# The recurrence's output with tokens on partitions, its squares summed along the free axis, turned by DMA

**Profile.** One profiled execution on the slowest core, in us unless ns is written; L12 is line 12 of the kernel. 1 busy time (PEld: TensorE's weight loads), 2 busy tenths in 40 slices (PEclk: granted clock), 3 DMA queues, 4 the chain that ended last, 5 costly groups with the idle time before them and its releaser, 6 DMA issues.

```text
span 1457.6 us, 25296 instructions; the slowest of 8 cores (1453.6 to 1457.6 us)
## 1 busy us (share of the span) xinstructions
PE 1412.7 (97%) x7709; PEld 669.7 (46%) x7858; DVE 805.5 (55%) x1230; ACT 663.6 (46%) x1204; POOL 601.1 (41%) x961
## 2 busy tenths in 40 slices
PE   4999999999999998999999999999999999999997
PEld 2545455454554544444444444444444444444443
DVE  3475665656557575536635635745644644654652
ACT  3886777777778574223313413413322323322322
POOL 3274453745437556215414514414424423422430
PEclk9999999999999999999999999999999999999999
DMA  9956555665655899960051051042033024013002
GB/s 195 194 110 169 128 154 142 121 149 119 169 121 138 169 192 192 173 198 15 2 159 44 2 138 65 2 116 73 15 79 110 15 59 130 16 45 115 30 1 87
DMA packets 125012, 151.20 MB, mean 104 GB/s; under 512 B 93520, under 2 KB 93648, under 8 KB 124880
## 3 DMA queue, kind: packets, MB, share of 16 engines
q1 hardware_dynamic: 117824, 124.40, 32.2%
q0 software_dynamic: 7056, 25.17, 10.9%
HBM read 119.14 MB, written 33.55 MB: 105 GB/s over the span
## 4 chain that ended last, share of the span: by engine, by line
PE 93%; DMA 5%; issue 1%; DVE 0%; POOL 0%; SPq 0%; ACT 0%; DVEq 0%; ACTq 0%; POOLq 0%
PE ps L730 39%; PE ps L740 20%; PE ps L609 15%; PE ps L719 7%; PE ps L640 4%; DMA wd<-w_down 3%; PE ps L691 1%; DMA wi<-w_in 1%; PE ps L701 1%; PE ps L630 1%; PE ps L619 1%; DMA xr<-x 1%; PE ps L661 1%; PE ps L673 1%; PE ps L680 0%
## 5 line engine op out<-in xcount | busy, mean ns | idle before, releaser
L730 PE MATMUL ps<-uT,wg 128*128 128x512 bf16 x1380 | 316.0, 380 | 5.9 <-DVE actT L1004 4.0
L730 PE MATMUL ps<-uT,wu 128*128 128x512 bf16 x1378 | 315.2, 379 | 1.5
L740 PE MATMUL ps<-wd,actT 128*128 128x512 bf16 x1380 | 307.9, 381 | 5.0 <-DMA wd<-w_down 3.4
L609 PE MATMUL ps<-uT,wi 128*128 128x512 bf16 x998 | 233.2, 381 | 2.7 <-DVE uT L909 1.3
L740 PEld LDWEIGHTS ps<-wd,actT 128*128 128x128 bf16 x1408 | 138.1, 98 | 172.2 <-issue 8.1
L730 PEld LDWEIGHTS ps<-uT,wg 128*128 128x128 bf16 x1408 | 137.6, 98 | 170.5 <-issue 6.9
L730 PEld LDWEIGHTS ps<-uT,wu 128*128 128x128 bf16 x1408 | 137.3, 98 | 165.4 <-issue 0.7
L1123 POOL TENSOR_SCALAR R<-R,csts 128x512 f32<-128x512 f32 x176 | 166.2, 944 | 86.7 <-ACT R L882 85.5
L876 ACT ACTIVATE R<-ps 128x512 f32<-128x512 f32 x176 | 104.3, 593 | 205.8 <-DVE R L994 142.2
L1004 DVE TENSOR_TENSOR actT<-ps,R 128x512 bf16<-128x512 f32 x176 | 120.3, 688 | 138.0 <-PE ps L730 101.7
L882 ACT ACTIVATE R<-R 128x512 f32<-128x512 f32 x176 | 108.9, 627 | 186.3 <-DVE R L994 146.6
(11 more groups left out here) (118 smaller groups left out, 1495.6 us busy)
## 6 DMA issues: line engine op xcount, KB each, us to landing
xr<-x SPq DMA_DIRECT2D x34, 512.0 KB, 5.2
h_mid<-xr SPq DMA_DIRECT2D x32, 512.0 KB, 4.4
xa<-h_mid SPq DMA_DIRECT2D x32, 512.0 KB, 6.3
xr<-h_mid SPq DMA_DIRECT2D x32, 512.0 KB, 5.3
out<-xr SPq DMA_DIRECT2D x32, 512.0 KB, 2.8
xa<-x SPq DMA_DIRECT2D x30, 512.0 KB, 4.6
wi<-w_in POOLq DMA_DIRECT2D x11, 512.0 KB, 15.4
wg<-w_gate POOLq DMA_DIRECT2D x11, 512.0 KB, 18.8
```

The source lines that it names most:

```text
L609: ins = mm(ps[bank[piece][0]][:, 0:T], lhsT=wt[:, kc, m * P:(m + 1) * P], rhs=uT[t % 2][:, kc, :], start=(kc == 0), stop=(kc == KC - 1))
L730: ins = mm(ps[bank[piece][0]][:, 0:T], lhsT=wbt[w][:, kc, m * P:(m + 1) * P], rhs=vT[:, kc, :], start=(kc == 0), stop=(kc == KC - 1))
L740: ins = mm(ps[bank[piece][0]][:, 0:512], lhsT=actT[:, c, s * P:(s + 1) * P], rhs=wbt[w][:, c % 4, :], start=(c == 0), stop=(c == NFC - 1))
```

**Old kernel.**

- time, median of 2 runs: 1460.33 us (1459.96 to 1460.7)
- the profiled execution's own time: 1459.13 us
- its span, slowest of 8 cores (1453.6 to 1457.6): 1457.6 us
- TensorE matmuls (PE) busy: 1412.7 us, 97%
- VectorE (DVE) busy: 805.5 us, 55%
- ScalarE (ACT) busy: 663.6 us, 46%
- GpSimd (POOL) busy: 601.1 us, 41%
- mean granted TensorE clock of the cores: 0.994 to 0.995
- hardware DMA queue: packets, MB, share of 16 engines: 117824, 124.40, 32.2%
- chain that ended last: PE 93%, DMA 5%, issue 1%
- square of o, ScalarE, 128x512, first stage: 593 ns
- its Ln and Exp, ScalarE: 599 and 630 ns
- product with the gate, GpSimd: 1317 ns
- product into mixT, VectorE, x32: 740 ns

**Computes.**

```python
def rmsnorm(x, w, eps=EPS):
    inv = lax.rsqrt(jnp.mean(x * x, axis=-1, keepdims=True) + eps)
    return x * inv * w
...
    u = rmsnorm(h, norm_mix_w)
    hq, hf, hi, hg, att = split(u @ w_in)        # four of 512 columns, att of 768
    f = lb + (1.0 - lb) * sigmoid(hf)
    # S_t = diag(f_t) S_{t-1} + (1 - f_t) v_t^T,  o_t = S_t^T q_t, in chunks of 64 tokens; 4 heads, 128 x 128
    o_hg = hgrn2_chunkwise(hq * HG_DK ** -0.5, 1.0 - f, hi, log(f))
    o_hg = rmsnorm(o_hg, hg_norm_w)              # over the 128 values of each head
    o_hg = o_hg * silu(hg)
    o_att = sliding_window_attention_with_sinks(aq, ak, av, sinks)
    h = h + concatenate([o_hg, o_att]) @ w_out
    v = rmsnorm(h, norm_ffn_w)
    gate = causal_depthwise_conv(v @ w_gate, conv_w, conv_b)      # D_FF = 2816
    h = h + (silu(gate) * (v @ w_up)) @ w_down
    return rmsnorm(h, final_norm_w)
```

**Modification.** The output matmuls of the recurrence swap their operands, so that tokens come on partitions and values on the free axis. Z, the masked scores, becomes one matrix of 128 x 128 a head, and the pairs of matmuls with 64 columns become single ones of 128 (scores and output). The squares are summed by VectorE along the free axis; GpSimd scales, adds epsilon and takes the power -0.5 of four numbers a token; the gate projection is computed with tokens on partitions too, and GpSimd multiplies it by the norm's weight ahead of time. VectorE forms the product in four pieces, one a head, into a buffer oh, and a transposing DMA turns it into mixT (piece h on SyncE's list; on GpSimd's list h is the product of gate and weight). In the last two super-tiles TensorE turns it and ScalarE copies it to mixT (piece J). The matmul with ones (r on TensorE's list) and the logarithm and exponential (r on ScalarE's) are gone. The lists are changed to fit.

```diff
 PERIOD = {
     "pe": """
-a00 u0 f0 s0 a01 f1 o0 v0 a10 u1 v1 s1 a11 v2 q0 p0 yp0 yp1 r0 q1 s2 a20 f2 f3 v3 o1 a21 y00 r1 q2
-p1 u2 j0 a30 j1 a31 s3 o2 u3 j2 r2 j3 p2 y01 y10 y11 o3 ak p3 r3 q3 g0 g1 g2 g3 y20 av y21
+a00 u0 f0 s0 a01 f1 o0 v0 a10 u1 v1 s1 a11 v2 q0 p0 yp0 yp1 q1 s2 a20 f2 f3 v3 o1 a21 y00 q2
+p1 u2 j0 a30 j1 a31 s3 o2 u3 j2 j3 p2 y01 y10 y11 o3 ak p3 q3 g0 g1 g2 g3 y20 av y21
 """,
     "act": """
-n0 n1 s0 a00 f0 a01 f1 a10 v0 v1 a11 e0 o0 s1 v2 r0 e1 a20 f2 f3 o1 a21 s2 v3 r1 e2 a30 s3 j0 j1 o2
-a31 r2 j2 n2 j3 e3 o3 fx n3 ak r3 g0 g1 g2 g3
+n0 n1 s0 a00 f0 a01 f1 a10 v0 v1 a11 e0 o0 s1 v2 e1 a20 f2 f3 o1 a21 s2 v3 e2 a30 s3 j0 j1 o2
+a31 j2 n2 j3 e3 o3 fx n3 ak g0 g1 g2 g3
 """,
     "dve": """
-s0 c0 u0 b0 b1 u1 s1 d0 yp0 q0 yp1 s2 q1 c1 m0 b2 b3 y00 d1 u2 m1 q2 s3 d2 fx u3 m2 y01 c2 y10 y11
-c3 d3 q3 av y20 m3 y21
+s0 c0 u0 b0 b1 u1 s1 d0 r0 yp0 q0 yp1 m0 s2 q1 c1 b2 b3 y00 r1 d1 u2 m1 q2 s3 r2 d2 fx u3 m2 y01 c2
+y10 y11 r3 c3 d3 m3 q3 av y20 y21
 """,
     "pool": """
-s0 x00 x01 b0 s1 b1 s2 x10 x11 m0 x20 b2 x21 m1 s3 b3 m2 x30 x31 m3
+s0 x00 x01 b0 h0 s1 b1 s2 x10 x11 r0 h1 x20 b2 x21 r1 h2 s3 b3 r2 h3 x30 x31 r3
 """,
     "sp": """
-t0 i0 l0 zp k0 w2 k1 k2 i1 l1 t1 l2 t2 l3 i2 i3 k3 t3 z0 w3 z1 z2 w4 w5
+t0 i0 l0 zp k0 h0 w2 k1 k2 i1 l1 h1 t1 h2 l2 t2 l3 i2 i3 k3 t3 h3 z0 w3 z1 z2 w4 w5
 """,
 }
...
 LATE = {
     "pe": """
-u0 s0 a00 f0 a01 v0 o0 s1 yp0 a10 yp1 a11 f1 p0 u1 v1 p1 r0 f2 s2 u2 a20 v2 v3 a21 f3 q0 o1 s3 u3
-a30 j0 q1 a31 r1 j1 ak I0 p2 q2 I1 y00 o2 j2 q3 r2 y01 y10 y11 o3 I2 j3 r3 av p3 g0 g1 g2 I3 g3 y20
+u0 s0 a00 f0 a01 v0 o0 s1 yp0 a10 yp1 a11 f1 p0 u1 v1 p1 f2 s2 u2 a20 v2 v3 a21 f3 q0 o1 s3 u3
+a30 j0 q1 a31 j1 ak I0 p2 q2 I1 J0 y00 o2 J1 j2 q3 y01 y10 y11 o3 I2 J2 j3 av p3 g0 g1 g2 I3 J3 g3 y20
 y21
 """,
...
+        def heads_turned(t, s):
+
+            return ev("ohe", t, s) if t >= NST - 2 else dma("hx", t, s)
...
+                elif kind == "g":
+                    t, s = key
+                    line.wait_ge(*turned(0, t, s))
+                    line.wait_ge(s_wi[2], 16)
+                    line.wait_ge(s_wi[3], 16)
+                    bank_wait(piece)
+                    for kc in range(KC):
+                        wt = wi[2 + kc // 4][:].rearrange("p (a b) -> p a b", b=512)
+                        ins = mm(ps[bank[piece][0]][:, 0:512], lhsT=uT[t % 2][:, kc, s * P:(s + 1) * P], rhs=wt[:, kc % 4, :], start=(kc == 0), stop=(kc == KC - 1))
+                    ins.then_inc(sems["proj"], 1)
...
                     for h in range(4):
-                        mm(ps[BANK_H1][:, h * 64:(h + 1) * 64], lhsT=k[:, h, c0:c0 + P], rhs=q[:, h, c0 + 64:c0 + P], start=True, stop=True)
-                    for h in range(4):
-                        ins = mm(ps[BANK_H1][:, 256 + h * 64:320 + h * 64], lhsT=k[:, h, c0:c0 + P], rhs=q[:, h, c0:c0 + 64], start=True, stop=True)
+                        ins = mm(ps[BANK_H1][:, h * P:(h + 1) * P], lhsT=k[:, h, c0:c0 + P], rhs=q[:, h, c0:c0 + P], start=True, stop=True)
                     ins.then_inc(sems["sc"], 1)
...
                     for h in range(4):
                         v = vtok[t % 2][:, s, h * P:(h + 1) * P]
                         o0 = h * P
-                        mm(ps[BANK_O][:, o0:o0 + P], lhsT=Sbf[s % 2][:, h, :], rhs=qtT[t % 2][:, h, c0:c0 + P], start=True, stop=False)
-                        mm(ps[BANK_O][:, o0 + 64:o0 + P], lhsT=v, rhs=Z[s % 2][:, 0, h, :], start=False, stop=False)
-                        ins = mm(ps[BANK_O][:, o0:o0 + 64], lhsT=v, rhs=Z[s % 2][:, 1, h, :], start=False, stop=True)
+                        mm(ps[BANK_O][:, o0:o0 + P], lhsT=qtT[t % 2][:, h, c0:c0 + P], rhs=Sbf[s % 2][:, h, :], start=True, stop=False)
+                        ins = mm(ps[BANK_O][:, o0:o0 + P], lhsT=Z[s % 2][:, h, :], rhs=v, start=False, stop=True)
                     ins.then_inc(sems["o"], 1)
-                elif kind == "h7":
-                    line.wait_ge(*ev("sq", *key))
-                    bank_wait(piece)
-                    mm(ps[BANK_H1][:, 0:512], lhsT=ones[:], rhs=sq[:], start=True, stop=True).then_inc(sems["ss"], 1)
...
+                elif kind == "oh":
+                    t, s = key
+                    line.wait_ge(*ev("mixa", t, s))
+                    bank_wait(piece)
+                    pv = ps[bank[piece][0]][:].bitcast(BF16).rearrange("p (c t) -> p c t", t=P)
+                    for c in range(4):
+                        ins = eng.transpose(out=pv[:, c, :], in_=oh[s % 2][:, c * P:(c + 1) * P], identity=ident[:])
+                    ins.then_inc(sems["ohp"], 1)
...
                 elif kind == "out":
                     t, s, nh = key
-                    line.wait_ge(*ev("mixa", t, s))
+                    line.wait_ge(*heads_turned(t, s))
                     line.wait_ge(*attention_turned(t, s))
...
                     line.wait_ge(*ev("o", *key))
-                    act(out=sq[:], in_=ps[BANK_O][:], func=AF.Square).then_inc(sems["sq"], 1)
-                elif kind == "h7":
-                    t, s = key
-                    line.wait_ge(*ev("ss", *key))
-                    if 4 * t + s >= 2:
-                        line.wait_ge(*ev("mixa", *prev(*prev(t, s))))
-                    act(out=rs[s % 2][:], in_=ps[BANK_H1][:], func=AF.Ln, scale=1.0 / P, bias=EPS).then_inc(sems["lnr"], 1)
-                    line.wait_ge(*ev("lnr", *key))
-                    act(out=rs[s % 2][:], in_=rs[s % 2][:], func=AF.Exp, scale=-0.5).then_inc(sems["rs"], 1)
+                    act(out=sqf[:], in_=ps[BANK_O][:].rearrange("p (h v) -> p h v", v=P), func=AF.Square).then_inc(sems["sq"], 1)
...
-                    tt(out=Z[s % 2][:, 0], in0=ps[BANK_H1][:, 0:256].rearrange("p (h t) -> p h t", t=64), in1=hm[:, 0].unsqueeze(1).to_broadcast([P, 4, 64]), op=ALU.mult)
-                    tt(out=Z[s % 2][0:64, 1], in0=ps[BANK_H1][0:64, 256:512].rearrange("p (h t) -> p h t", t=64), in1=hm[0:64, 1].unsqueeze(1).to_broadcast([64, 4, 64]), op=ALU.mult).then_inc(sems["z1"], 1)
+                    sc = ps[BANK_H1][:].rearrange("p (h t) -> p h t", t=P)
+                    tt(out=Z[s % 2][:, :, 64:P], in0=sc[:, :, 64:P], in1=hm[:, 0].unsqueeze(1).to_broadcast([P, 4, 64]), op=ALU.mult)
+                    tt(out=Z[s % 2][0:64, :, 0:64], in0=sc[0:64, :, 0:64], in1=hm[0:64, 1].unsqueeze(1).to_broadcast([64, 4, 64]), op=ALU.mult).then_inc(sems["z1"], 1)
                 elif kind == "h2":
...
+                elif kind == "h7":
+                    t, s = key
+                    line.wait_ge(*ev("sq", *key))
+                    if 4 * t + s >= 2:
+                        line.wait_ge(*ev("mixa", *prev(*prev(t, s))))
+                    eng.tensor_reduce(out=rss[:, s % 2, :], in_=sqf[:], axis=mybir.AxisListType.X, op=ALU.add).then_inc(sems["ss"], 1)
                 elif kind == "h9":
                     t, s = key
-                    cs = slice(s * P, (s + 1) * P)
+                    line.wait_ge(*ev("rs", *key))
                     line.wait_ge(*ev("rg", *key))
-                    if t > 0:
-                        line.wait_ge(*ev("ho", t - 1, s, 1))
-                    stt(out=mixT[:, 0:4, cs], in0=ps[BANK_O][:].rearrange("p (h t) -> p h t", t=P), scalar=hgw, in1=rs[s % 2][:].rearrange("p (h t) -> p h t", t=P), op0=ALU.mult, op1=ALU.mult).then_inc(sems["mixa"], 1)
+                    if 4 * t + s >= 2:
+                        before = prev(*prev(t, s))
+                        line.wait_ge(*(ev("ohp", *before) if before[0] >= NST - 2 else dma("hx", *before)))
+                    for h in range(4):
+                        hs = slice(h * P, (h + 1) * P)
+                        ins = stt(out=oh[s % 2][:, hs], in0=ps[BANK_O][:, hs], scalar=rss[:, s % 2, h:h + 1], in1=gsil[:, s, hs], op0=ALU.mult, op1=ALU.mult)
+                    ins.then_inc(sems["mixa"], 1)
...
                     eng.tensor_tensor(out=Sp[:], in0=Tst[:], in1=fx[:, t % 2, :, s:s + 1].to_broadcast([P, 4, P]), op=ALU.mult).then_inc(sems["sp"], 1)
-                elif kind == "h9":
-                    t, s = key
-                    line.wait_ge(*ev("rs", *key))
-                    line.wait_ge(*ev("gsil", t, 3))
-                    rv = rs[s % 2][:].rearrange("p (h t) -> p h t", t=P)
-                    eng.tensor_tensor(out=rv, in0=rv, in1=gsil[:, :, s * P:(s + 1) * P], op=ALU.mult).then_inc(sems["rg"], 1)
+                elif kind == "gs":
+                    t, s = key
+                    line.wait_ge(*ev("gsil", t, s))
+                    gv = gsil[:, s, :].rearrange("p (h v) -> p h v", v=P)
+                    eng.tensor_tensor(out=gv, in0=gv, in1=hgw.unsqueeze(1).to_broadcast([P, 4, P]), op=ALU.mult).then_inc(sems["rg"], 1)
+                elif kind == "h7":
+                    rv = rss[:, key[1] % 2, :]
+                    line.wait_ge(*ev("ss", *key))
+                    eng.tensor_scalar(out=rv, in0=rv, scalar1=1.0 / P, scalar2=EPS, op0=ALU.mult, op1=ALU.add).then_inc(sems["sv"], 1)
```

(91 more changed lines are left out.)

20 lines of the change are left out of this document (10 added, 10 removed), and 10 rows, old and new, of tables (WB_AFTER, place, wb_place).

**Effect.** Change in run time: +1.3%.

| | before | after |
|---|---|---|
| time, median | 1460.36 us | 1479.42 us (1478.38 to 1482.1, 7 runs) |
| ratio, 95% interval | | 1.0133 (1.012 to 1.0147) |
| span of the slowest core | 1457.6 us | 1477.9 us |
| mean granted clock of the cores | 0.994 to 0.995 | 0.989 to 0.993 |

The change makes the kernel 1.3% slower, about 19 us. Slow runs (one of the six before, 1604.99 us) are left out of every ratio, here and in the experiments. The page after (core 7): busy time of each engine with its share of the span, the 40 slices, and the hardware DMA queue.

A forecast was written before the change was run, and what follows sets the result against it. The prediction took TensorE to bound the first 560 us, where the change acts. Its terms, 6.7 + 3.2 + 0.5 - 1.8, gave 8.6 us less; with one or two possibly lost it predicted 1452.5 us, 8 in 10 between 1445 and 1465.

The forecast's parts named there:

- What TensorE sheds: 0.21 us a sub-tile for the matmul with ones: TensorE, each of 32 sub-tiles: the matmul that summed the squares leaves, 0.21 us each, together 6.7 us gained.
- Joining the scores gives 0.10 us a sub-tile: TensorE's scores: eight matmuls of 64 columns take 0.33 us, four of 128 take 0.23; together 3.2 us gained.
- The 0.5 us estimated for the four instructions fewer in the output matmuls: TensorE's output matmuls: they keep 1024 columns and lose four instructions; 0.5 us gained in the sum, by estimate.
- The turns cost 8 x 0.23 us on TensorE: TensorE, last two super-tiles: eight added turns of four 128-column transposes each, together 1.8 us lost.
- would cause no wait in most places: Output projections: the transposing DMA lands after about 3.3 us, behind a dozen or so projections of 1.73 us each.
- VectorE has the room, being busy 36 of 60 us: VectorE: about 1 us more work a sub-tile, 4 us a super-tile, by estimate, fits its free time.
- one or two us on the recurrence's own bank coming free late: Recurrence's bank: VectorE's longer queue frees it late, above all before the fourth sub-tile; one or two us may be lost.
- The strongest other side was 1484 us: VectorE's in-order queue and 24 more transposing DMAs on SyncE's queue each hold TensorE; 32 us lost against 8.6 gained.

The follow-up runs named there:

- the six others: Changed kernel without root, square, norm, turn, or norm and turn, or with root on ScalarE; against the kernel before: 1.010, 1.008, 1.0061, 1.0078, 0.9976, 1.0157.

**Why the prediction was wrong.**

Forecast were 1452.5 us (1445 to 1465), a gain of 8.6 us on TensorE with one or two lost; measured were 1479.42 us, a ratio of 1.0133 (1.012 to 1.0147), 19 us slower. In what follows a super-tile is 512 tokens and has four sub-tiles, and there are eight; the first stage, up to the MLP, is where the change acts; time lost or gained is how much later or earlier TensorE starts the same piece of work, by the timelines of all eight cores (median). The main cause is that the new norm and the new turn put late pieces into the lists of VectorE and ScalarE, which are worked off strictly in order, ahead of pieces for which TensorE waits. With norm and turn left out the changed kernel took 0.9976 of the time before (0.9963 to 0.9989). With the norm alone left out it was 1.0061 (1.0044 to 1.0079), with the turn alone left out 1.0078 (1.0053 to 1.0102).

- *What TensorE sheds: 0.21 us a sub-tile for the matmul with ones.* Right. With norm and turn left out TensorE gained 0.95 us in each of five super-tiles of four sub-tiles, and the matmul makes 0.86 of it (0.216 us from start to start, four times).
- *Joining the scores gives 0.10 us a sub-tile.* Wrong: 0.01. The eight matmuls of 64 columns took 0.33 us up to the start of attention's scores, four of 128 take 0.32 up to the same. The forecast had held the 0.33 against 0.23 of another group, which has a dense projection behind it; the tenth of a microsecond belongs to the step to attention's matmuls, with 64 partitions, and stayed. This term was 3.2 us of the 8.6 and came to some 0.3. The 0.5 us estimated for the four instructions fewer in the output matmuls came to 0.3 (0.456 to 0.447 us a sub-tile).
- *The turns cost 8 x 0.23 us on TensorE.* Only TensorE's own time was counted. A turn by TensorE is also a copy by ScalarE, and that stood behind a square of 1.05 us and another copy; TensorE waited 2.93 us for it at one place. The last two super-tiles lost 14.7 us, with the turn left out 4.2. That the transposing DMAs of the first six would cause no wait in most places was right: they landed after 3.6 us and cost under 0.2 us a super-tile (on two of the eight cores an output projection did wait for one, up to 1.9 us).
- *VectorE has the room, being busy 36 of 60 us.* This step failed most. The share of busy time says nothing of where in the list the work falls. The forecast put one or two us on the recurrence's own bank coming free late; TensorE waited instead at dense and output projections, whose evictions stood behind the norm in VectorE's list. The norm left out gave back 10.9 us of the 19.1 by which the last matmuls of the kernel, the last down projection, started late. Taken apart with the turn in place, roughly: 3.0 us for the root (GpSimd made it behind four mask selects and took 1.05 us for the power, while VectorE stood idle 3.49 us), 3.0 for the wait for ScalarE's square (VectorE idle 2.92 us at one place), and 4.9 for the reduction's own 0.68 us a sub-tile, which lengthens a run of evictions whose last one TensorE is waiting for. These parts are not clear of the spread between runs: counted from the recurrence's first output up to the MLP alone they are 7.6, 2.4 and 4.9. Clear of it are the root's share in super-tile 0 (5.5 us lost, 1.8 without the root) and the reduction's in super-tiles 1 to 5 (1.6 us gained with its work kept and its wait gone, 4.1 without it).
- *No price for the clock.* The sum of the forecast had no term for it. After four of the stalls, each of 2.5 to 3.4 us, eight matmuls of 512 columns took 3.0 to 3.6 us where they take 1.9: TensorE ran at 1.2 GHz and not at 2.4. That is 1.1 to 1.7 us more behind each, some 6 us in all; the kernel before had one such stretch in the same part, at 574 us, on three of its eight cores, and the changed one has its four on all.
- *The strongest other side was 1484 us, by VectorE's in-order queue and the DMAs, about 1 us a sub-tile.* The kind of cause was right for VectorE, but it was taken for a small risk, and spread evenly. In fact 20 of the 21 us lost up to the MLP fell in super-tile 0 and the last two. Super-tile 0 works off the same lists as the five behind it, where VectorE waits for the root as well (2.11 us in super-tile 1) and TensorE has the output projections of the super-tile before, 3.5 us, to run meanwhile; in super-tile 0 these are missing. That is read from the timelines, and no run tested it. The last two have lists of their own.

The Trainium skill, in the table at the head of "TensorE: Matmul & The Clock Gate", has VectorE, ScalarE and GpSimd as strict first-in, first-out queues, with weight loads of TensorE alone pulled ahead. The trace agrees: VectorE stood idle for 3.49 us with evictions ready behind its product. The same page, in "What's actually happening", says that half rate is the array's default and activity releases it; this trace agrees, with a granted clock of 0.83 between 470 and 480 us, where TensorE had stood still for 2.51 us, and of 1.00 again between 500 and 510. "VectorE: DVE Perf Modes", in the section on the TRN2 errata, says that instructions which read from SBUF pay a fixed extra latency each, so that many small tiles pay it many times. The products here read one operand from PSUM and one from SBUF, so they are not that case alone; the trace goes the same way, with 0.74 us for the one product of 512 elements and 1.12 for the four of 128 together.

What stays open: how much the wait for weights at the start takes, as the first gate projection now needs both halves of them. The changed kernel was 1.3 us late at the recurrence's first output and the six others 1.8 to 3.3, with the cores of one run up to 6 us apart there. Whether moving the pieces within the lists, with nothing left out, would give the gain was not tried; the one such move, the root from GpSimd to ScalarE, did not (1.0157).

**What to carry to other kernels.**

Where every engine works off a fixed list, price a new piece by what stands behind it: its own time, the time that it may wait for its inputs, and the half clock after a stall of TensorE. Busy shares and latencies of single steps don't have that. Look at the first and the last periods by themselves, since pieces are missing there or stand in another order, and with them the slack that hides a wait. A piece moved to another engine can take its wait along (1.0157 with the root on ScalarE). And take the time of a small group of matmuls up to the same follower in both kernels.

**What the runs showed of the hardware.**

The power of a 128x4 tile by GpSimd took 1.02 us (median of 32), five times as long as the scaling of the same tile (0.19 us). Eight matmuls of 64 columns and four of 128 take practically the same time (0.33 and 0.32 us up to attention's scores, 0.24 and 0.23 up to the recurrence's output): joining matmuls that small gave 0.01 us here. The step from matmuls over 128 partitions to attention's over 64 showed as about 0.1 us (0.33 against 0.24 us for the same eight matmuls of scores). After TensorE had stood still for 2.5 to 3.4 us, the next eight matmuls of 512 columns took 3.0 to 3.6 us instead of 1.9.
